# Third layer's modulation moved to VectorE in three stages, with a reordered head and scan end

## The edit

Layer 2's 24 units of modulation are summed by VectorE: part 0 beside the out projection of layer 0 (`out_units`), part 1 in the attention (`ATTN_AT`, half a unit before and half after a `divide`), part 2 in the pooling layer. Layer 3's last part moves from the pooling layer to its out projection. The orders of splits and gate products in the attention shift. In the head the four late units of modulation are loaded ahead of the first weights, and the first tokens are modulated and projected by halves of the channels. At the end of layer 0's scan VectorE, ScalarE and TensorE take their work in another order. Cut to its core:

```diff
-                [(0, 0, 4), (0, 4, 8), (1, 0, 6), (1, 6, 8), (2, 0, 8)],
+                [(part, 0, 8) for part in range(MOD_PARTS)],
...
+    POOL_SUMS = [(2, 2), (3, 0), (3, 1)]
...
+    def out_units(L):
+        return {0: units_of(2, 0), 2: units_of(3, 2)}.get(L, [])
...
+    ATTN_FIRST = 3
+    ATTN_AT = {(0, 4): 3, (0, 5): 4, (1, 4): 5, (2, 1): 6, (2, 3): 7}
...
-                    pe_mod_units(pe, L + 1, n, layer_units(L + 1)[2 * q:2 * q + 2], 5)
+            if (g, slot) == (3, 1):
+                pe.wait_ge(s["turned_a"], 3 * NKV)
+                pe_mod_fold(pe, 2, 1, 5)
...
+                if (g, m) in ATTN_AT:
+                    dve_mod_half(dve, attn_units()[ATTN_AT[g, m]], 0)
...
                 divide(n)
+                if (g, m) in ATTN_AT:
+                    dve_mod_half(dve, attn_units()[ATTN_AT[g, m]], 1)
...
                 for c in (8, 9, 14, 15, 10, 11) if last_layer(L) else range(4, 12):
                     dve_split(dve, L, "out", c, 0)
+                    if out_units(L):
+                        dve_mod_unit(dve, out_units(L)[c - 4])
...
-        stage_a(pe, L, 0)
+        stage_a(pe, L, 0, (0, 1))
         if mods:
             pe_mod_units(pe, *mods, units[2:], 6)
         stage_a(pe, L, 1, (0, 1))
         pe_scan_lat(pe, L, g, mods)
+        stage_a(pe, L, 0, (2, 3))
         stage_a(pe, L, 1, (2, 3))
...
-        for u in range(HEAD_UNITS - 4):
+        for u in range(HEAD_UNITS):
             load_head(u)
...
+    def pe_head_begin(pe):
+
+        for half in range(2):
+            pe_tiles_ready(pe, 0, half + 1)
+            ssd_pe_dt(pe, 0, 0, SEG, (4 * half, 4 * half + 4))
+            project(pe, bank[0], (0, "x", 0), 0, None, 0, SEG, (4 * half, 4 * half + 4))
...
-        if L % 3 == 2:
-            pool.wait_ge(mod_folded, MOD_PARTS)
+        if L in (1, 2):
+            pool.wait_ge(mod_folded, mod_folds(*((2, 1) if L == 1 else (3, 1))))
...
         dve_affine_half(dve, s, 3, tiles[3])
+        if L == 2:
+            dve_mod_col(dve, 3, 2, 2)
         dve_h_lo(dve, s, 3, tiles[3])
```

More of the change, by code:

```diff
@@ L235, in backbone, with pool_units, attn_units @@
     POOL_UNITS = (0, 5, 12, 19, 24)
-    def pool_units(L, g):
-        return layer_units(L + 1)[POOL_UNITS[g]:POOL_UNITS[g + 1]] if L + 1 < depth else []
+    POOL_SUMS = [(2, 2), (3, 0), (3, 1)]
+    def pool_units(g):
+        return [u for x in POOL_SUMS for u in units_of(*x)][POOL_UNITS[g]:POOL_UNITS[g + 1]]
+    def out_units(L):
+        return {0: units_of(2, 0), 2: units_of(3, 2)}.get(L, [])
+    NPAIR = 6
+    ATTN_FIRST = 3
+    ATTN_AT = {(0, 4): 3, (0, 5): 4, (1, 4): 5, (2, 1): 6, (2, 3): 7}
+    SPLIT_AT = {(0, 2): ("q", 3, 0), (0, 3): ("q", 3, 1), (1, 0): ("g", 2, 0), (1, 1): ("g", 2, 1),
+                (1, 2): ("g", 3, 0), (1, 3): ("g", 3, 1), (1, 5): ("out", 0, 0), (2, 0): ("out", 1, 0),
+                (2, 4): ("out", 2, 0), (2, 5): ("out", 3, 0)}
+    def attn_units():
+        return units_of(2, 1)
     def add_units(units):
@@ L255, in backbone @@
             add_piece("w", L, "z", GRP - 1)
[L256 to L260, removed]
+            add("w", L, "out", 0, 0)
+            add("w", L, "out", 1, 0)
+            if step_sum(L, GRP):
+                add_units(units_of(*step_sum(L, GRP)))
+            add("w", L, "out", 2, 0)
+            add("w", L, "out", 3, 0)
         elif L % 3 == 1:
-            for what, i in (("k", 0), ("v", 0), ("q", 0), ("g", 0), ("q", 1), ("q", 2), ("g", 1)):
+            units = attn_units()
+            for what, i in (("k", 0), ("v", 0), ("q", 0)):
                 add_piece("w", L, what, i)
[L264 to L273, removed]
+            add_units(units[:2])
+            add_piece("w", L, "g", 0)
+            add_units(units[2:ATTN_FIRST])
+            add_piece("w", L, "q", 1)
+            add_piece("w", L, "q", 2)
+            add_piece("w", L, "g", 1)
+            for n in range(NPAIR * NKV):
+                if divmod(n - 1, NPAIR) in SPLIT_AT:
+                    add("w", L, *SPLIT_AT[divmod(n - 1, NPAIR)])
+                if divmod(n, NPAIR) in ATTN_AT:
+                    add_units([units[ATTN_AT[divmod(n, NPAIR)]]])
         else:
@@ L277, in backbone @@
             for g in range(4):
-                units = pool_units(L, g)
+                units = pool_units(g)
                 for t in range(2):
@@ L296, in backbone @@
             add("w", L, "out", c, 0)
+            if 4 <= c < 12:
+                add_units(out_units(L)[c - 4:c - 3])
         add_early(L, (2,))
@@ L484, in three_pass, with project @@
         return pe.matmul(o, lo_s, hi_m, start=False, stop=last)
-    def project(pe, o, key, t, done, t0=0, t1=TOK):
-        for k in range(KT):
+    def project(pe, o, key, t, done, t0=0, t1=TOK, ks=(0, KT)):
+        for k in range(*ks):
             if k % 4 == 0:
@@ L519, in pe_mod_units, with mod_acc, mod_folds, dve_mod_half @@
             pe_mod_unit(pe, u, b, col, u[3] == MOD_SUMS[L][n][1], u[3] == MOD_SUMS[L][n][2] - 1)
-    def mod_acc(n, v):
-        return (lng_b, lnb_b)[v][:, :] if n == 1 else gate_b[:, v, :]
-    def dve_mod_unit(dve, unit):
[L527 to L541, removed]
+    def mod_acc(L, n, v):
+        if (L, n) == (2, 0):
+            return (pr[:, :, :].rearrange("p a n -> p (a n)"), prT[:, :, :, :].rearrange("p a k n -> p (a k n)"))[v]
+        if (L, n) == (3, 0):
+            return (lng_b, lnb_b)[v][:, :]
+        if (L, n) == (3, 2):
+            return (Hs, xw)[v][:, 0:2, :, :].rearrange("p k d n -> p (k d n)")
+        return gate_b[:, v, :]
+    def mod_folds(L, n):
+        return MOD_PARTS * (L - 2) + n + 1
+    def dve_mod_half(dve, unit, v):
+        L, _, n, k = unit
+        if v == 0:
+            r = MR_OF[unit]
+            dve.wait_ge(raw_full[r % RS], LOADS[r])
+            if (L, n) in ((2, 2), (3, 1)) and not k:
+                dve.wait_ge(mod_folded, mod_folds(L, n) - (1 if L == 2 else 2))
+            if k:
+                dve.wait_ge(mod_summed, mod_units_until(L, n) + k)
+        w, acc, scale = raw[:, MR_OF[unit] % RS, :], mod_acc(L, n, v), c_col[:, k, v:v + 1]
+        if k:
+            made = dve.scalar_tensor_tensor(acc, w, scale, acc, ALU.mult, ALU.add)
+        else:
+            made = dve.tensor_scalar(acc, w, scale, None, ALU.mult)
+        if v:
+            made.then_inc(mod_summed, 1)
+    def dve_mod_unit(dve, unit):
+        dve_mod_half(dve, unit, 0)
+        dve_mod_half(dve, unit, 1)
     def pe_mod_fold(pe, L, n, b):
@@ L546, in pe_mod_fold @@
         for v in range(2):
-            cols = mod_acc(n, v).rearrange("p (a j n) -> p j a n", j=4, n=32)
+            cols = mod_acc(L, n, v).rearrange("p (a j n) -> p j a n", j=4, n=32)
             for j in range(4):
@@ L571, in dve_mod_col @@
         part, k0, k1 = MOD_SUMS[L][n]
-        dve.wait_ge(*((mod_folded, n + 1) if last_layer(L) else (mod_summed, mod_units_until(L, n + 1))))
+        dve.wait_ge(*((mod_folded, mod_folds(L, n)) if L >= 2 else (mod_summed, mod_units_until(L, n + 1))))
         if mods_until(L, n):
@@ L648, in ssd_project @@
         proj_bank_free(pe, L, i, k)
+        if last_layer(L) and i == 0 and k == 2:
+            pe.wait_ge(mod_turned, mods_until(3))
         if i == 0 and k < 2:
@@ L927, in ssd_act_step @@
             exps((0, 1))
-            for c in range(4):
+            for c in (0, 1):
+                act_yhi(act, L, c)
+            for n in range(2, nc):
+                steps(n)
+            for c in (2, 3):
                 act_yhi(act, L, c)
@@ L931, in ssd_act_step @@
                 act_split(act, L, "out", c, 0)
-            square(g - 1, 0)
             exps(range(2, nc))
-            for n in range(2, nc):
-                steps(n)
-            square(g - 1, 1)
+            squares(g - 1)
             for c in range(4, 12):
@@ L1173, in ssd_dve_step @@
                 dve_split(dve, L, "out", c, 0)
+            decay(2)
             state(0)
-            state(1)
             mix(0)
             mix(1)
+            state(1)
             state(2)
-            for c in range(4):
+            for c in (0, 1):
                 dve_ylo(dve, L, c)
-            decay(2)
-            for c in (2, 3):
-                dve_split(dve, L, "out", c, 0)
             decay(3)
-            y_ctx(g)
             mix(2)
@@ L1189, in ssd_dve_step @@
             mix(3)
+            y_ctx_intra(g)
+            for c in (2, 3):
+                dve_ylo(dve, L, c)
+                dve_split(dve, L, "out", c, 0)
+            y_ctx_scaled(g)
+            y_ctx_inter(g)
             y_lat(g)
@@ L1346, in backbone, with ssd_pe_dt @@
     t256 = lambda buf, k: buf[:, :, :, :].rearrange("p a h n -> p (a h n)")[:, 256 * k:256 * k + 256]
-    def ssd_pe_dt(pe, L, t0, t1):
+    def ssd_pe_dt(pe, L, t0, t1, ks=(0, KT)):
         s = lay[L]
         hi, lo = pe_unit(pe, L, "dt", 0, 0)
-        for k in range(KT):
+        for k in range(*ks):
             c = slice(64 * k, 64 * k + 64)
@@ L1660, in pe_out @@
```

(129 more changed lines are left out.)

13 lines of the change are left out of this document (removed).

## What the kernel has to compute

```python
sc, scc = silu(c), silu(c_ctx)
for i in range(4):
    shift_x, scale_x, gate_x = split(sc @ mod_w[i] + mod_b[i], 3)
    shift_c, scale_c, gate_c = split(scc @ mod_w[i] + mod_b[i], 3)
    hx = x * (1 + scale_x) + shift_x
    hc = ctx * (1 + scale_c) + shift_c
    # i = 0, 3: Mamba-2 scan (conv, SiLU gate, chunked scan both ways, RMS norm, out projection)
    # i = 1:    grouped-query attention, 16 heads, 4 KV heads, rotary, SiLU gate
    # i = 2:    windowed means (2, 4, 8, 16), linear per group, SiLU gate
    out_x, out_c = mixer[i](hx, hc)
    x   = layer_norm(alpha * x + gate_x * out_x, ln_g[i], ln_b[i])
    ctx = layer_norm(alpha * ctx + gate_c * out_c, ln_g[i], ln_b[i])   # not in the last layer
return x
```

## The kernel as it stood

| | us |
|---|---|
| time, median of 3 runs (lowest, highest) | 1456.61 (1455.66, 1457.94) |
| profiled execution's own time | 1452.48 |
| its span | 1451.2 |
| TensorE busy | 1376.4 (95%) |
| VectorE busy | 1134.3 (78%) |
| ScalarE busy | 716.2 (49%) |
| GpSimd busy | 296.0 (20%) |

### Profiler output for the unedited kernel

The page is one execution under the profiler, slowest core; times in us unless marked ns, Lnnn a source line. Parts: engine busy times, 40 slices in busy tenths (PEclk is TensorE's granted clock), DMA queues, the critical chain, the costliest instruction groups (busy, mean ns, idle before and its releaser), DMA issues.

```text
span 1451.2 us, 21790 instructions
## 1 busy us (share of the span) xinstructions
PE 1376.4 (95%) x8233; PEld 1137.7 (78%) x8233; DVE 1134.3 (78%) x1664; ACT 716.2 (49%) x1231; POOL 296.0 (20%) x324
## 2 busy tenths in 40 slices
PE   3799999999989999999899999999999999999987
PEld 2788888888867799776578878888788788888875
DVE  0699988988984568767748779888438999999996
ACT  1565666565662353545544332323334666665562
POOL 1033333344241021001000000000001243344350
PEclk8999999999999999999999999999999999999999
DMA  9257655676644312324332346354531455655553
GB/s 351 74 173 200 191 160 167 184 220 179 180 154 158 118 48 88 117 85 164 131 118 85 99 135 204 125 164 155 187 117 31 123 131 151 154 132 132 145 162 142
DMA packets 135864, 211.71 MB, mean 146 GB/s; under 512 B 9744, under 2 KB 102864, under 8 KB 135760
## 3 DMA queue, kind: packets, MB, share of 16 engines
q1 hardware_dynamic: 121616, 163.08, 35.4%
q0 software_dynamic: 12096, 44.34, 12.2%
q10 hardware_dynamic: 2048, 2.90, 0.6%
HBM read 208.75 MB, written 1.54 MB: 145 GB/s over the span
## 4 chain that ended last, share of the span: by engine, by line
PE 70%; DVE 15%; ACT 7%; issue 3%; DMA 2%; SPq 2%; POOL 1%; ACTq 0%; DVEq 0%; POOLq 0%
PE ps L482 19%; PE ps L484 19%; PE ps L483 19%; DVE w_lo L451 2%; PE ps L702 2%; PE ps L513 2%; DVE xc L1020 2%; PE ps L2103 1%; ACT Wb L877 1%; PE ps L2087 1%; DVE stats L1894 1%; DVE resid L1890 1%; DVE ps L1887 1%; PE ps L693 1%; PE ps L665 1%
## 5 line engine op out<-in xcount | busy, mean ns | idle before, releaser
L482 PE MATMUL ps<-h_hi,w_hi 128*128 128x512 f32 (+2 forms) x1088 | 407.7, 375 | 13.2 <-DVE w_lo L451 7.2
L484 PE MATMUL ps<-h_hi,w_lo 128*128 128x512 f32 (+2 forms) x1088 | 397.7, 365 | 0.0
L483 PE MATMUL ps<-h_lo,w_hi 128*128 128x512 f32 (+2 forms) x1088 | 397.4, 365 | 0.0
L451 DVE TENSOR_TENSOR w_lo<-raw,w_hi 128x1024 fp32r<-128x1024 f32 (+1 forms) x203 | 247.8, 1242 | 117.0 <-ACT w_hi L442 116.9
L442 ACT ACTIVATE w_hi<-raw 128x1024 fp32r<-128x1024 f32 (+1 forms) x203 | 207.3, 1051 | 151.8 <-PE ps L484 116.6
L482 PEld LDWEIGHTS ps<-h_hi,w_hi 128*128 128x128 f32 (+1 forms) x1088 | 204.9, 188 | 47.9 <-issue 11.8
L484 PEld LDWEIGHTS ps<-h_hi,w_lo 128*128 128x128 f32 (+1 forms) x1088 | 204.8, 188 | 33.3
L483 PEld LDWEIGHTS ps<-h_lo,w_hi 128*128 128x128 f32 (+1 forms) x1088 | 205.1, 189 | 31.3
L1020 DVE SCALAR_TENSOR_TENSOR xc<-ps,gp,xc 128x508 f32<-128x508 f32 (+1 forms) x224 | 161.4, 726 | 16.8 <-ACT xc L828 12.1
L484 PE MATMUL ps<-w_hi,ylo 128*128 128x512 f32 x376 | 148.8, 396 | 0.0
L482 PE MATMUL ps<-w_hi,h_hi 128*128 128x512 f32 (+1 forms) x336 | 118.8, 354 | 6.7 <-DVE w_lo L451 3.3
(11 more groups left out here) (282 smaller groups left out, 2456.3 us busy)
## 6 DMA issues: line engine op xcount, KB each, us to landing
raw<-in_mod_w SPq DMA_DIRECT2D x80, 512.0 KB, 4.4
raw<-in_ssm_w_in SPq DMA_DIRECT2D x64, 512.0 KB, 6.4
cum_b<-cum_scratch POOLq DMA_DIRECT2D x48, 512.0 KB, 9.5
raw<-in_ssm_w_in SPq DMA_DIRECT2D x66, 256.0 KB, 5.3
raw<-in_ssm_w_out SPq DMA_DIRECT2D x32, 512.0 KB, 4.6
raw<-in_pool_w_in SPq DMA_DIRECT2D x32, 512.0 KB, 4.4
raw<-in_attn_w_in SPq DMA_DIRECT2D x20, 512.0 KB, 3.8
raw<-in_pool_w_out SPq DMA_DIRECT2D x16, 512.0 KB, 4.2
```

The lines of the kernel that those rows point to most:

```text
L451: dve.tensor_tensor(lo, w_shaped(key, raw[:, r % RS, :], width), hi.bitcast(F32), ALU.subtract).then_inc(lo_done, 1)
L482: pe.matmul(o, hi_s, hi_m, start=first, stop=False)
L483: pe.matmul(o, hi_s, lo_m, start=False, stop=False)
L484: return pe.matmul(o, lo_s, hi_m, start=False, stop=last)
```

## Forecast, written ahead of the run

TensorE was taken to bound the kernel where the change acts. Gains of 8 (matmuls), 4 (head) and 2.5 us (scan's end), less 1 us (late splits or probabilities), made 13.5 us, so 1443 us, range 1435 to 1450 us.

## Timing with the edit

Change in run time: -1.5%.

The changed kernel takes 1434.93 us (median of 4 runs, 1433.03 to 1436.54) against 1456.13 us before. The ratio is 0.9853, 95% interval 0.9836 to 0.987, so 19 to 24 us are gone. 1443 us was forecast, with a range from 1435 to 1450 us.

What follows compares the result with a forecast made beforehand.

Steps and rivals of the forecast that it cites:

- the attention was counted as 7 us: Attention: net 10.9 us of matmuls leave TensorE, counted as 8 us for gap filling, less 1 us for late splits or probabilities.
- the risk: Attention: half units and shifted splits ahead of divides delay probabilities and loads, some 16 us, 1460 us; slower had chance 0.03.
- VectorE's share: Attention and out projections: VectorE takes 24 units, 61 us in all, with 1 us lost to late splits or probabilities.
- The folds: TensorE: three folds come back, 24 matmuls of the same size, costing about 1.5 us.
- The head: Before the first projection: earlier unit loads give about 2 us, halves of the channels 2 us more, together 4 us.
- The scan's end: Layer 0's scan, 400 to 440 us: TensorE idle 8.3 us, of which the new order gives back 2 to 3 us.

## Review

### Why the prediction was wrong

The forecast was 1443 us, faster by about 13 us. The direction and the place were right, the size was not: the kernel gained 21 us, just outside the range. In what follows a lead is how much earlier the same TensorE work starts in the trace of the changed kernel than in that of the kernel before, and the attention's loop is the stretch from its first to its last scores.

**The main cause.** The attention's loop went from 157.1 to 142.6 us, 14.5 of the 17.5 us that the two profiled executions differ by. It has three parts. Taking the third layer's 24 units off TensorE gives 12.2 us: with VectorE's part of them cut to 32 columns and the old order of its other work, the loop takes 144.9 us, a new fold of about 1 us included. Putting full units on VectorE then costs 4.6 us (149.5 us). Doing the splits and gate products ahead of the divide, and no longer between a divide and the next maximum, gives 6.9 us (142.6 us). By times, the changed kernel with the old order takes 1442.7 us against 1434.9 us. Taken the other way round the parts differ somewhat: with the units cut to 32 columns the order gives 5.1 us, and in the new order the full units cost 2.8 us.

**The step that failed first: the attention was counted as 7 us.** It was said that TensorE loses 10.9 us of matmuls net, but that part of the ten units in the last head group only filled gaps in which it waits for the softmax, so 8 us would count, less 1 us for late splits. The gaps were read from the stretch from 680 to 720 us, two thirds of which belong to the third head group. TensorE was busy 34.98 of 38.90 us in the third group and 27.81 of 30.10 us in the last. Some filling is there: with 19 of the 24 units left out of the kernel before, which then takes 1444.0 us, the eight of the last group gave 2.8 us, where by 0.50 us a unit and their wait of 2.3 us it would have been 6.3 us. It was outweighed by something that the sum lacked: a unit on TensorE also makes TensorE wait. Two loads (2.3 us) stood ahead of units in the second and third group. One start in the last group came 2.3 us late with no releaser in the trace, where the code waits for the sum before to be turned (VectorE turned it from 718.82 to 719.26 us, and the unit started at 719.36 us). After the change all these waits are gone. The eleven units left out of the first three groups gave 8.2 us, more than the 5.5 us at 0.50 us each.

**The step that was missing: the order.** It appeared only as the risk, that shifted splits ahead of the divides delay the probabilities. It is the other way round. Before, gate product and split, each with a wait for ScalarE, held back the next maximum; in the changed kernel with the old order 3.64 us pass between the last divide's start and that maximum, in the changed kernel 0.41 us. TensorE then waits 2.75 us for the softmax ahead of the last head group in the old order and 0.58 us in the new. Behind that wait comes a second cost that the forecast had no term for, TensorE's granted clock: it is 0.82 on average over the last head group in the old order and 0.93 in the new. Of the order's 6.9 us, 3.4 are idle time, and 3.4 are busy time for the same matmuls (143.16 against 139.71 us). The clock varies between executions of the same code, so this split is that of one execution each.

The new order is a gain only together with the units' move. Put alone into the kernel before it takes 1460.9 us, ratio 1.0041, because TensorE then waits 5.53 us for a unit's load. That load starts when a split on VectorE has freed its buffer, and the split ends 4.1 us later than before. With the units on VectorE, TensorE has no such wait.

**VectorE's share was right or undersized.** 1 us was counted for it. With the five units in the loop cut to 32 columns the kernel takes 1431.2 us, 3.7 us less by the medians and 2 us by the ratios (0.9839 against 0.9853), and the loop is 2.8 us shorter. 1.9 us of these are busy time at a lower clock (0.93 against 1.00 in the last head group), while the waits there are the same. So VectorE's work costs about 1 us in waits, as forecast, and up to 4 us if the clock is put down to it, which no run settles. The eight units beside layer 0's out projection are free, as forecast: VectorE went from 28.84 to 46.66 us busy in a stretch that kept its 63.40 us.

**The folds were undersized.** A fold was priced as 8 matmuls, 0.5 us. The trace records 16 (line 582, x8 for each of two accumulators), which take as long as two units, about 1.0 us; the lead fell from 5.6 to 4.5 us where the first new fold stands, ahead of the attention. The one in the pooling layer's out projection cost 0.4 us, as a wait of 0.5 us went there.

**The head was right.** 4 us were forecast, half from loading the units of modulation first and half from the halves. With the head's change alone the kernel takes 1450.1 us against 1455.7 us, ratio 0.9973, which is 3.9 us with an interval from 2.3 to 5.5 us. The last sum starts 2.2 us earlier, the first projection 4.0 us.

**The scan's end gave its idle time, and the clock took half of it.** 2 to 3 us were forecast; the lead grows from 4.1 to 5.6 us over the scan, so 1.5 us. The same work in the two kernels, before and after (length, busy of PE, PEld, DVE, ACT, POOL, granted clock, DMA share, GB/s):

```profile
398.90:441.40 42.50, 34.24 (x213) 26.44 (x212) 35.88 (x40) 24.26 (x45) 18.64 (x17) 1.00 0.42 133
```

```profile
394.90:435.80 40.90, 35.46 (x212) 27.70 (x211) 35.59 (x40) 24.16 (x45) 20.11 (x17) 0.96 0.45 137
```

TensorE's idle time went from 8.26 to 5.44 us, 2.8 us as forecast. Its busy time rose by 1.2 us at a granted clock of 0.96. That clock is not the new order's alone: with the head's change alone, and the scan's end as before, it is 0.83 from 415 to 425 us. The scan's end was read from the traces and not run by itself.

**Given back later.** The lead is 19.0 us at the attention's end and 17.5 us in the last scan. After the 0.4 us of the fold, 1.3 us go (from 18.7 to 17.4 us) where TensorE's granted clock is at its lower level in layer 3's first step. The windows of the changed kernel, the stretch before it first:

```profile
1120.00:1130.00 10.00, 10.00 (x68) 8.77 (x66) 9.65 (x17) 5.46 (x9) 1.78 (x2) 1.00 0.66 164
1130.00:1140.00 10.00, 8.34 (x37) 6.53 (x36) 9.58 (x22) 5.54 (x10) 4.58 (x5) 0.83 0.55 173
```

The kernel before does this work, 43 matmuls in place of 37 in 10 us, at a clock of 1.00:

```profile
1149.00:1159.00 10.00, 8.34 (x43) 6.69 (x42) 9.43 (x22) 6.19 (x12) 4.60 (x6) 1.00 0.57 173
```

TensorE was busy all of the 10 us before, and 8.34 of 10 us in both stretches; part of the one ran at 1.2 GHz and not at 2.4 GHz. Why only one of them is not settled.

### What to carry to other kernels

Work put on the engine that bounds a kernel costs its own duration and its own waits: a matmul that needs a load of its own can bring that load's delay onto TensorE's path, and here the waits of 24 small units came to 4.6 us beside 12 us of matmuls. Before calling such work a filler of gaps, look at what ends the idle time just ahead of it.

In this chain of maximum, exponential and divide between two engines, side work did better after the maximum, where the other engine is busy anyway, than after the divide. But test such an order together with what shares its buffers: the same new order lost 5 to 6 us with one owner of the units and won 8 us with the other.

Price a wait of TensorE by more than its length. Where the old order's wait of 2.75 us stood, the same matmuls also took longer behind it, and in the traces that was as much again as the idle time saved.

### What the runs showed of the hardware

- Four matmuls of 32 output partitions each, into four different groups of partitions, take TensorE hardly longer than one: two units cost 1.00 us with all of them and 0.95 us with a quarter. A price per record (28.9 us over 448) says nothing of what dropping some of the four gives. Dropping whole units freed 0.40 us of TensorE's busy time each.
- VectorE's multiply and add over 128x1024 took the same time into seven different buffers (means of 1276 to 1280 ns).
- The same TensorE work ran at the upper clock in one kernel and partly at the lower in the other, with 8.34 of 10 us busy in both (granted clock 1.00 and 0.83). A difference of about a microsecond between two kernels can be that alone.
- The same waits of TensorE, 0.58 and 1.25 us, stand in the last head group of the changed kernel and of the one with VectorE's units cut to 32 columns, with a granted clock of 0.93 in the one and 1.00 in the other. With a wait of 2.75 us ahead of the group it was 0.82 and 0.87 in the two kernels with VectorE's units and the old order.
